# Four reorderings in a two-layer hybrid diffusion backbone: norm tiles, decay exponentials, gate sigmoids and a residual reload

## The edit

It does four things. In every normalization, ScalarE instead of VectorE writes the high half of even tiles, and VectorE that of odd ones; a rest is taken two tiles behind the scaling instead of one. In the RWKV preparation, the exponentials of the decay go to the gap that follows from the products, also where that is one of the last two gaps of a block; before, they were moved to gap 1 of the next block then. In the merge, the sigmoid of the second gate tile stands ahead of the rounding of the fifth weight slab. And the residual's 3 MB are loaded by GpSimd at the start of the merge, right behind the wait for the phase's end, and not behind the first slab of the output projection.

```diff
--- before.py
+++ after.py
@@ -521,7 +521,7 @@
             engine.wait_ge(norm_rest.sem, norm_rest.ready(use, k))
 
         def wait_high(engine, use, k):
-            e = norm_high["act" if k % 2 else "dve"]
+            e = norm_high["dve" if k % 2 else "act"]
             engine.wait_ge(e.sem, e.ready(use, k // 2))
 
         def of_norm(half):
@@ -547,19 +547,20 @@
             dve.wait_ge(rs_made, 2 * use + 1)
             for k in range(KD):
                 if k >= 2:
-                    scaled_used = norm_high["act"] if k % 2 else norm_whole
-                    dve.wait_ge(scaled_used.sem, scaled_used.ready(use, k // 2 - 1 if k % 2 else k - 2))
+                    scaled_used = norm_whole if k % 2 else norm_high["act"]
+                    dve.wait_ge(scaled_used.sem, scaled_used.ready(use, k - 2 if k % 2 else k // 2 - 1))
                 nc.vector.tensor_tensor(NTMP[half][k % 2][:, lo:T], RES[:, k, lo:T], NRS[:, lo:T], ALU.mult).then_inc(ap_scaled.sem, 1)
-                if k % 2 == 0:
+                if k % 2:
                     dve.drain()
                     for s in segs:
                         gain, shift = affine(use, half, k, s)
                         last = nc.vector.tensor_scalar(of_norm(half)[0][:, k, SEGS[s][0]:SEGS[s][1]], NTMP[half][k % 2][:, SEGS[s][0]:SEGS[s][1]], gain, shift, ALU.mult, ALU.add)
                     last.then_inc(norm_high["dve"].sem, 1)
                     dve.drain()
-                if k:
-                    rest_dve(dve, use, half, k - 1, lo)
-            rest_dve(dve, use, half, KD - 1, lo)
+                if k >= 2:
+                    rest_dve(dve, use, half, k - 2, lo)
+            for k in (KD - 2, KD - 1):
+                rest_dve(dve, use, half, k, lo)
             dve.drain()
 
         def norm_act(act, use, half, segs):
@@ -571,7 +572,7 @@
                     gain, shift = affine(use, half, k, s)
                     last = nc.scalar.activation(WHOLE[half][k % 4][:, SEGS[s][0]:SEGS[s][1]], NTMP[half][k % 2][:, SEGS[s][0]:SEGS[s][1]], ACT.Identity, bias=shift, scale=gain)
                 last.then_inc(norm_whole.sem, 1)
-                if k % 2:
+                if k % 2 == 0:
                     for s in segs:
                         gain, shift = affine(use, half, k, s)
                         last = nc.scalar.activation(of_norm(half)[0][:, k, SEGS[s][0]:SEGS[s][1]], NTMP[half][k % 2][:, SEGS[s][0]:SEGS[s][1]], ACT.Identity, bias=shift, scale=gain)
@@ -1177,8 +1178,7 @@
                     act.preload_act_table_set(LOGEXP)
                     act.wait_ge(pre_dve.sem, pre_dve.ready(l, hq, k + 1))
                     nc.scalar.activation(TMP[6], TMP[7], ACT.Square).then_inc(pre_act.sem, 1)
-                    gap = max(at(("both", 0, d)) + 4, at(("norm", d)) - 1)
-                    yield gap if gap % GAPS < GAPS - 2 else (gap // GAPS + 1) * GAPS + 1
+                    yield max(at(("both", 0, d)) + 4, at(("norm", d)) - 1)
                     act.wait_ge(pre_dve.sem, pre_dve.ready(l, hq, k + 2))
                     nc.scalar.activation(E3, E3, ACT.Exp, scale=-DECAY)
                     nc.scalar.activation(E2, TMP[4], ACT.Exp, scale=DECAY)
@@ -2318,8 +2318,8 @@
             weights(0, 2)
             weights(0, 3)
             gates(0, 0)
+            gates(0, 1)
             weights(0, 4)
-            gates(0, 1)
             weights(0, 5)
             with act.Fori(0, KD // 2 - 1) as i:
                 for b in range(2):
@@ -2339,6 +2339,7 @@
             pool.wait_ge(att_spilled[0].sem, att_spilled[0].ready(l, att_spilled[0].passes - 1, 16))
             rest(0, 1)
             phase_wait(pool, "pool")
+            pool.dma_start(resid[:, :], a["resid_dram"] if l else a["x"]).then_inc(resid_back, 16)
             if l < DEPTH - 1:
                 pool.dma_start(vec[:, :], a["vec"][l + 1, :, :]).then_inc(s_wload, 16)
             for u in range(3, NM):
@@ -2452,8 +2453,6 @@
                 pool.wait_ge(y_high.sem, y_high.ready(l, 0, m + 1))
                 nc.gpsimd.tensor_tensor(W_LO[m % 2], slots[m % 4][:, :], W_HI[m % 2], ALU.subtract).then_inc(y_low.sem, 1)
                 pool.drain().then_inc(slab_used[m % 4], 1)
-                if m == 0:
-                    pool.dma_start(resid[:, :], a["resid_dram"] if l else a["x"]).then_inc(resid_back, 16)
 
 
         ff = Carve(0)
```

## The computation

```python
def rms_norm(x, g):
    y = x * lax.rsqrt(jnp.mean(x * x, axis=-1, keepdims=True) + EPS)
    return y * g

def merge_branches(gate_u, branches, w_up, w_o):
    gates = jax.nn.sigmoid(gate_u.reshape(gate_u.shape[:-1] + (N_BRANCH, D_MODEL)))
    proj = jnp.einsum('btnm,nmd->btnd', jnp.stack(branches, axis=-2), w_up)
    return jnp.sum(gates * proj, axis=-2) @ w_o

for l in range(DEPTH):
    hx = rms_norm(x, norm_g[l, 0]) * (1.0 + sc1) + sh1
    y_x, y_c = token_mixing(hx, hc, ...)            # conv, RWKV, attention, then merge_branches
    x = x + gate1 * rms_norm(y_x, norm_g[l, 1])
    hx = rms_norm(x, norm_g[l, 2]) * (1.0 + sc2) + sh2
    x = x + gate2 * rms_norm(swiglu(hx, w_ffn_in[l], w_ffn_out[l]), norm_g[l, 3])
    ...                                             # the same for the context tokens in layer 0
```

## Where the time went without the edit

| | before |
|---|---|
| median of 3 runs (lowest, highest) | 3490.0 us (3489.08, 3491.31) |
| profiled execution: time, span | 3489.08 us, 3487.3 us |
| TensorE matmul busy | 3279.2 us, 94% of the span |
| VectorE, ScalarE, GpSimd busy | 43%, 34%, 24% |
| chain that ended last, by engine | PE 78%, DVE 7%, issue 4%, ACT 3%, DMA 2% |
| mean DMA rate | 105 GB/s |

### Its profile

How to read it: one execution, slowest core, us unless ns; L and a number is a source line. 1 busy time by engine, 2 the same in 40 slices (tenths; PEclk the granted TensorE clock), 3 DMA queues, 4 the chain that set the end, 5 groups by cost and what they waited for, 6 DMA issues and landing times.

```text
span 3487.3 us, 78526 instructions
## 1 busy us (share of the span) xinstructions
PE 3279.2 (94%) x33764; PEld 2584.7 (74%) x33764; DVE 1514.7 (43%) x2846; ACT 1171.1 (34%) x2475; POOL 826.9 (24%) x518
## 2 busy tenths in 40 slices
PE   7999999999999999999999889999999988989998
PEld 5777777777777787788888666676767666768886
DVE  4445454554355562300044464656564356530033
ACT  4333333332233433311112353333333344342222
POOL 2211111111122233122233222111111133434453
PEclk9999999999999999999999989999999999999999
DMA  5423333334255443121112233333233243622322
GB/s 205 141 90 110 108 115 106 93 121 135 82 180 165 135 166 116 30 65 62 65 48 67 78 95 105 91 87 88 84 93 110 63 147 101 213 68 97 97 90 73
DMA packets 246698, 364.84 MB, mean 105 GB/s; under 512 B 154096, under 2 KB 155376, under 8 KB 245888
## 3 DMA queue, kind: packets, MB, share of 16 engines
q1 hardware_dynamic: 226976, 294.57, 27.9%
q10 hardware_dynamic: 14976, 35.66, 2.6%
q0 software_dynamic: 4448, 30.24, 2.5%
HBM read 291.20 MB, written 69.21 MB: 103 GB/s over the span
## 4 chain that ended last, share of the span: by engine, by line
PE 78%; DVE 7%; issue 4%; ACT 3%; DVEq 2%; DMA 2%; POOLq 1%; POOL 1%; SPq 1%; PEld 1%; PEldq 0%; ACTq 0%
PE banks L279 21%; PE banks L280 18%; PE banks L281 18%; PE banks L1617 3%; PE banks L1604 2%; PE banks L1613 2%; PE banks L392 1%; PE banks L978 1%; PE banks L1572 1%; PE banks L1626 1%; PE banks L1006 1%; DMA slot<-in_w_mix 1%; PE banks L1964 1%; POOLq L2335 1%; DVE arena L594 1%
## 5 line engine op out<-in xcount | busy, mean ns | idle before, releaser
L864 POOL TENSOR_TENSOR slot_rounded<-slot,branch_weights_high 128x512 fp32r<-128x512 f32 x188 | 245.5, 1328 | 1406.3 <-ACT branch_weights_high L859 1405.0
L281 PE MATMUL banks<-hx_rounded,slot_rounded 128*128 128x512 f32 (+1 forms) x1624 | 573.3, 353 | 0.0
L279 PE MATMUL banks<-hx_rounded,branch_weights_high 128*128 128x512 f32 (+1 forms) x1280 | 512.8, 401 | 39.3 <-DVE arena L1321 15.3
L279 PE MATMUL banks<-hx_high,weight_parts 128*128 128x512 f32 (+1 forms) x1512 | 537.9, 356 | 10.9 <-DVE hx_low L542 10.4
L280 PE MATMUL banks<-hx_low,weight_parts 128*128 128x512 f32 (+1 forms) x1512 | 538.3, 356 | 0.0
L281 PE MATMUL banks<-hx_high,weight_parts 128*128 128x512 f32 (+1 forms) x1512 | 536.3, 355 | 0.0
L280 PE MATMUL banks<-resid_rounded,branch_weights_high 128*128 128x512 f32 (+1 forms) x1280 | 451.4, 353 | 0.0
L281 PEld LDWEIGHTS banks<-hx_rounded,slot_rounded 128*128 128x128 f32 x1624 | 310.7, 191 | 43.8
L279 PEld LDWEIGHTS banks<-hx_rounded,branch_weights_high 128*128 128x128 f32 x1280 | 244.0, 191 | 120.5 <-issue 60.9
L279 PEld LDWEIGHTS banks<-hx_high,weight_parts 128*128 128x128 f32 x1512 | 286.9, 190 | 55.0 <-issue 13.8
L281 PEld LDWEIGHTS banks<-hx_high,weight_parts 128*128 128x128 f32 x1512 | 286.4, 189 | 41.3
(11 more groups left out here) (259 smaller groups left out, 5880.2 us busy)
## 6 DMA issues: line engine op xcount, KB each, us to landing
slot<-in_w_mix SPq DMA_DIRECT2D x120, 512.0 KB, 4.1
slot<-in_w_ffn_in SPq DMA_DIRECT2D x88, 512.0 KB, 3.5
arena<-chunk_inputs SPq DMA_DIRECT2D x48, 640.0 KB, 4.3
arena<-in_w_ada SPq DMA_DIRECT2D x50, 512.0 KB, 4.6
slot<-in_w_ffn_out SPq DMA_DIRECT2D x44, 512.0 KB, 3.5
slot<-in_w_ada SPq DMA_DIRECT2D x40, 512.0 KB, 3.9
chunk_inputs<-arena SPq DMA_DIRECT2D x80, 256.0 KB, 3.7
arena<-side_projections POOLq DMA_DIRECT2D x16, 1152.0 KB, 6.4
```

What stands on the lines that cost most here:

```text
L279: first = nc.tensor.matmul(out, w_hi, x_hi, start=start, stop=False)
L281: return first, nc.tensor.matmul(out, w_lo, x_hi, start=False, stop=stop)
L864: last = nc.gpsimd.tensor_tensor(slots_r[g % 3][:, half], slots[g % 3][:, half], weights_high(g)[:, half], ALU.subtract)
```

## Measured

The kernel now needs 0.78% more time.

| | before | after |
|---|---|---|
| median | 3489.54 us (4 runs, 3488.94 to 3491.31) | 3514.72 us (4 runs, 3509.67 to 3520.62) |
| ratio to before, 95% interval | | 1.0078 (1.0065 to 1.0090) |
| profiled execution: time, span | 3489.08 us, 3487.3 us | 3515.96 us, 3514.1 us |
| TensorE busy, mean granted clock | 3279.2 us, 0.983 | 3286.2 us, 0.981 |

A forecast was written before the change was run, and what follows sets the result against it. The prediction took TensorE to set the pace, its idle time at the head of a stage being what counts. Normalizations 4.5, residual load -2.5, second layer's merge 4 and exponentials 3 gave +9 us: 3499 us, range 3487 to 3511.

The forecast's parts named there:

- In the first layer the longer products of the merge hide both delays, cost 0: Layer 0's merge: longer products there were to hide GpSimd's hold and the gate swap's delay, so nothing was added.
- In the second layer GpSimd's hold and the swapped order delay the same slab, overlap, and cost 4 us together: Layer 1's merge: hold to about 2977 and a sigmoid starting at 2974.05 both delay the fifth slab, overlapping: +4 us.
- GpSimd, at its drain behind a rest, is held until the load lands, and so the fifth slab's rest comes late: Layer 1's merge: the moved residual load holds GpSimd from about 2966 to 2977 or later; within the +4 us.
- The output projection gets 2.5 us back, since the load is no longer issued there: Output projection: the residual load seemed to hold GpSimd's drain until 3043.6; moving it returns TensorE's lost 2.5 us.
- Normalizations +4.5 us, as each first product comes 1.5 us later: Four normalizations: the first rest waits for ScalarE's writes, first product +1.5 us, slightly less in one: about +4.5 us.
- Exponentials at the end of a block, ahead of ScalarE's last copies, +3 us, mostly under filler products: RWKV preparation: about 3.4 us of ScalarE work at six block changes, mostly under TensorE's filler products: +3 us together.

## Review

### Why the prediction had the direction and missed the size

The forecast was slower, by 9 us, with 3511 us as the upper end; the kernel became about 25 us slower. The mechanisms named are in the traces, with other weights, but one was missing: the moved load makes the gates land later, and the swapped order passes that on to the weight slab. So the cost of the merge was set to zero in the first layer and far too low in the second. The exponentials were set somewhat low as well, by the traces.

**Main cause: the fifth weight slab in both merges. The merges with their output projections gained 13.9 of the 26.8 us by which the span grew.** A slab is a block of weights; ScalarE rounds it and GpSimd takes the rest before TensorE can multiply with it. The swapped order put ScalarE's rounding of that slab behind a sigmoid that waits for the second gate tile, and the moved 3 MB residual load made that tile land later: 9.7 us from its issue and not 6.6 in layer 0, 10.9 and not 4.6 in layer 1. TensorE stood still for 5.4 us and 8.3 us. With the order alone it waited 1.6 and 0.8 us there; with the load moved too, and nothing else, the gates landed 3.4 and 6.8 us later, and the waits were 3.4 and 6.8 us longer. The two edits together, with nothing else changed, took 1.0028 of the time of before (+10 us, 6 to 14); with both put back, about half of the full change's 24 us was gone. In traces, these stages gained 15.1 us with the two edits alone and 15.4 in a second execution of the full change, and at most 2.3 in the three kernels with neither edit (normalizations changed, exponentials moved, and both).

- *In the first layer the longer products of the merge hide both delays, cost 0: this step failed.* Longer products alone are no cover. In the trace of before, the products of the first two slabs had run between 1214.8 and 1224.9, while VectorE was still splitting branch tiles; from 1225.17 on only those of the third and the fourth were left, and TensorE came to the fifth slab some 8.5 us later. After the change it was there at 1243.1, the gates landed at 1244.4, and the sigmoid, the slab's rounding and its rest came behind that. The wait was 5.4 us, and then products ran at a granted clock of 0.54 for 3.6 us, which lost another 1.6: 7.0 us where 0 was forecast.
- *In the second layer GpSimd's hold and the swapped order delay the same slab, overlap, and cost 4 us together: mis-sized.* They did not overlap, they followed each other: the load delayed the gates, and the gates delayed the slab. The wait was 8.3 us. The prediction had the sigmoid starting where it did before, and had not charged the gate load for the competition. Net of the 2.5 us that the output projection got back, merge and projection gained 6.9 where 1.5 was forecast.
- *GpSimd, at its drain behind a rest, is held until the load lands, and so the fifth slab's rest comes late: the mechanism is right, its weight was not.* With the load alone moved, the fifth slab's rest in layer 1 began at 2983.88, right at the landing (2971.40 + 12.3), 6.5 us behind the end of its rounding; TensorE lost 3.1 us, and the time was 1.0002 (0.9992 to 1.0012) of before. With the load issued from ScalarE's queue, so that GpSimd was free, the kernel with both edits still took 1.0034 (1.0022 to 1.0045) of before. So the hold is not what the full change pays for.
- *The output projection gets 2.5 us back, since the load is no longer issued there: right.* TensorE's wait for GpSimd there is gone.
- *Normalizations +4.5 us, as each first product comes 1.5 us later: about right in the sum.* The wait ahead of layer 0's first FFN product grew from 6.03 to 7.54 us, the +1.5 that was worked out. Between the two traces, the start of the same instructions shifted by 2.1, 0.6, 1.9 and at most 0.6 us in the four stages, 5.2 together; with the normalizations alone changed the kernel took 1.0012 (1.0000 to 1.0023) of before. In layer 0's FFN only 0.6 of the 1.5 stayed at the stage's end, which the prediction did not have.
- *Exponentials at the end of a block, ahead of ScalarE's last copies, +3 us, mostly under filler products: right mechanism, too low if anything.* In layer 0's RWKV stages the new wait of TensorE for ScalarE's last copies adds up to 8 to 9 us, and a wait for VectorE shrinks from 8.7 to between 4.2 and 4.9 us, so +4 to +5 us. The cover by filler products was not there: TensorE stood for up to 2.6 us at a block change. The first trace of the full change gained 8.1 us in those stages, as TensorE also ran longer at the lower clock: over the 20 us from 235 on the granted clock was 0.65 and then 0.84, and before 0.83 and then 1.00. With the exponentials alone moved it stayed at 1.00 behind the same wait of 2.6 us, and the second execution of the full change gained 5.2. With this part alone changed the kernel took 1.0004 of before (0.9994 to 1.0013), and beside the other parts it was worth about 8 us by the times; whether it truly costs more in company, or only by the spread of the runs, is not settled.

While layer 1's gates were under way in the kernel after (2987 to 3001 us), the load's queue took 53.0% of the time of the 16 DMA engines and the queue with the gates 24.9%. The Trainium skill, "DMA: Bandwidth & Descriptors", section "Issuing engines are not separate DMA queues", says that transfers started by the scalar, sync or gpsimd engine end on the same 16 DMA engines and interleave. This case agrees: beside the load from GpSimd's queue the first layer's gates landed after 9.7 us, beside the load from ScalarE's after 8.4, and without it after 6.6.

### What to carry to other kernels

An engine that works through its list in order, as ScalarE did here, joins waits: before a step that needs a transfer is put ahead of a step that does not, look at when that transfer lands, and charge it for every large transfer that the same change puts beside it. Delays of one slab are added, not overlapped, when one of them is the other's cause. When cover is counted, count it from the product that TensorE is really at when the wait begins, and add the products that then run at the lower clock.

### What the hardware showed that was not expected

- GpSimd, after it has issued the 3 MB load, runs one more operation and then takes no next one until the load has landed: with the load alone moved, it was idle for 8.10 us in layer 1, to within 0.2 us of the landing, with its input long ready. The kernel before shows it too, in the output projection: idle for 7.71 us, until 0.3 us behind the landing of a load of 10.5 us. Where ScalarE's queue issued the load, GpSimd was free: in layer 1 the next slab's load, for which it clears the slot, was issued 0.1 us behind the end of its rest (2974.01 and 2974.11).
- The same wait of 2.64 us, at the same place of layer 0's RWKV stages, was followed in both executions of the full change by a granted clock of 0.50 (the 1.2 GHz level), and with the exponentials alone moved by 1.00 (2.4 GHz). In one execution of the full change the clock was back at 1.00 from 242 us on, in the other still 0.73 between 246 and 250. The Trainium skill, "TensorE: Matmul & The Clock Gate", section "What's actually happening", says that the point at which the clock changes differs from run to run of one kernel; these two executions agree. A stage's gain read from one pair of traces can therefore be off by some 4 us: with all but the exponentials changed, the same stages gained 4.0 us, and with the normalizations alone they lost 0.2, though neither change is made in these stages.
